# Two layers of a hybrid decoder: state maps behind the fourth mask, and three orders between compression and heads changed

## The chip, the cores and the metric

The kernel runs on one core of a Trainium2 chip. The metric is the device time of one execution in microseconds (us); the number given for a kernel is the median of its runs. The engines are TensorE (PE; its weight loads are listed as PEld), VectorE (DVE), ScalarE (ACT), GpSimd (POOL) and SyncE (SP), which only issues DMAs here.

## The reference, cut to what matters

Two layers (`DEPTH` = 2) over 256 tokens of width 1024. Each layer runs three token mixers on one projection of the normed residual, then cross-attention into 256 memory tokens, then a channel mixer (dense in layer 0, top-2-of-8 experts in layer 1).

```python
for l in range(DEPTH):
    proj = rmsnorm(h, mix_norm[l]) @ w_in[l]
    u, cq, ckv, kr, nq, nkv, ngate = jnp.split(proj, offsets, axis=-1)
    y_ssm = ssm_mixer(u, ...)      # 16 groups of a 64-dim complex state, scanned over the tokens
    y_mla = mla_mixer(cq, ckv, kr, ...)   # 6 heads; q = [q_nope, rope(q_rope)], k = [k_nope, rope(k_rope)]
    y_nsa = nsa_mixer(nq, nkv, ngate, ...) # 6 heads, three branches: compressed, selected, window
    h = h + concat(rmsnorm(y_ssm), rmsnorm(y_mla), rmsnorm(y_nsa)) @ w_out[l]
    h = h + cross_attn(h, mem, ...)
    h = h + (swiglu(...) if l % 2 == 0 else moe_swiglu(...))
# ssm_mixer: input bu = u @ (f * b), state h_t = a h_(t-1) + bu_t (complex), and
#   y = einsum(h_r, c_re) - einsum(h_i, c_im) + d * u
#   with f_r, f_i = ((a-1)/lambda), the zero-order-hold factor of each state
# nsa_compress: gelu(flat(blocks + pe) @ w1) @ w2, 15 compressed tokens per group
```

## The kernel before, in words

Everything of one layer is on one core; the tokens lie in two tiles of 128. Weights stream from HBM in chunks of 1 MB through a ring of six slots. Each fp32 chunk is used as two parts: ScalarE copies it, rounded, into an "upper" tile (`layer_chunk_upper`, L500) and VectorE subtracts that from the chunk into a "lower" tile (`layer_chunk_lower`, L504); TensorE then does three matmuls for each product (`split_product`, L480 to L482).

Each engine's instruction queue is in an order written out by hand, once for each layer (`for l in range(L)`), and it runs strictly in that order. Results go to five PSUM banks in rotation: the list `JOBS` gives the order, each job with the engine that drains it, and a matmul may write a bank once the job five places before it is drained (`wait_free`).

The stretch that the change touches lies between the last of the first seven chunks and the head loop, and comes once in each layer.

- TensorE: `vs` (chunk 6); transposes `cqT`, `ckvT`, `kwT`; `hid` (64 small matmuls, L1504); `bu0`, the input of state block 0 (`state_inputs`, L1465); `qr`, the rotary part of the queries (L1512); `qn0`, `qn1`; `bu1`; `kn0`, `kn1` (L1526); `vm0`, `vm1`; `kcv`; `bu2`; `qT`; `sc`, the scores of the compressed branch (L1555); then `state_outputs((0, 1))` (L1473), which needs the maps `cp` (`ct_ready`) and the first two rotated states of GpSimd (`state_ready`); then scores of heads 0, 1, 2 (L1575, L1577) and `oc0`, `oc1`.
- VectorE: drains of the compression's inputs `kc`; the output maps `cp` (six tensor operations of 128 x 256 which multiply `ct` by the factors `fr`, `fi`, with scratch in the tile `pt`); `hid`; `states(0)`; the rotation of `qr` into `qrow` (`rotate`, six operations of 128 x 192); `states(1)`; three small drains of `kcv`; `states(2)`; the softmax of the compressed branch; masks of scores 0, 1, 2; `oc0`, `oc1`; `memory_lower` (eight operations of 128 x 256, L2273); the lower part of chunk 7 (L504). One `states(j)` is two products from PSUM, an addition, a subtraction and two scans (L2265).
- GpSimd: for each of the eight state blocks, once VectorE's scan is done, four operations that rotate the state back (`tmpp`, L2555). In layer 0 it also builds the rotation tables by doubling until shortly before the first state.

After that comes the head loop, `for i in range(18)`, with three heads of lead: at each `i`, scores for `scored_at(i)` (head 3 at i = 0, 4 at i = 1, 5 at i = 2, then pairs), the masks on VectorE (`masked_scores`), exponentials on ScalarE, transposes `pT` (L1648), outputs. At i = 2, 6, 10, 14 (`MEMK`) a chunk of the memory's keys is multiplied: `mk0` (chunk 7) is 48 matmuls of 128 x 256 and needs all eight tiles of `memory_lower` and the lower part of chunk 7. At i = 1, 3, 5, 7, 9 a further state block enters (`STATES`), and at i = 4, 8, 13 a pair of states is put out (`STATES_OUT`). Score 5 at i = 2 stands in the bank of score 3, so it waits until mask 3 is done.

Of the kernel before, what the change touches and what calls it, by code (L numbers as in the profile page):

```python
# [21 lines left out]
ALU = mybir.AluOpType  # L22
# [7 lines left out]
P = 128  # L30
# [66 lines left out]
_job("ck", "dve")  # L97
_job("cv", "dve", 5)
_job("vs", "act", 6)
for _n, _e in (("cqT", "act"), ("ckvT", "act"), ("kwT", "act"), ("hid", "dve"), ("bu0", "dve"), ("qr", "dve"), ("qn0", "act"),  # L100
               ("qn1", "act"), ("bu1", "dve"), ("kn0", "act"), ("kn1", "act"), ("vm0", "act"),
               ("vm1", "act"), ("kcv", "dve"), ("bu2", "dve"), ("qT0", "act"), ("qT1", "act"), ("qT2", "act"), ("sc", "dve"),
               ("s0", "dve"), ("s1", "dve"), ("pcT", "act"), ("s2", "dve"), ("oc0", "dve"), ("oc1", "dve")):
    _job(_n, _e)
HEADS = 18
LEAD = 3
MEM_FIRST, MEM_VALUES = 7, 11
MEMK = {2: 0, 6: 1, 10: 2, 14: 3}
STATES = {1: 3, 3: 4, 5: 5, 7: 6, 9: 7}
STATES_OUT = {4: (2, 3), 8: (4, 5), 13: (6, 7)}  # L110
PAIR_ORDER = (0, 3, 1, 4, 2, 5)


# [83 lines left out]
def trunk(nc, x, firsts, mem, weights, lparams, consts, onehot, relb, fgain, out, scratch, biasline, routed, expert_out, mem_cols):  # L197
    with ExitStack() as ctx:
# [26 lines left out]
        ckvT = sb("ckvT", [P, T])  # L225
# [9 lines left out]
        pt = sb("pt", [P, 2, 512])  # L235
# [266 lines left out]
        def layer_chunk_lower(dve, l, c):  # L502
            dve.wait_ge(wt_upper[l], c + 1)
            dve.tensor_tensor(lower[:, c % RING, :], ring[:, c % RING, :], f32(upper_slot(c)), ALU.subtract).then_inc(wt_split[l], 1)  # L504
# [804 lines left out]
        def _(pe):  # L1309
            mm = pe.matmul  # L1310

            def finish(name, ins):

                ins.then_inc(mm_done[l] if JOBS[index(name)][2] is None else weights_used, 1)
# [108 lines left out]
            for l in range(L):  # L1423
# [37 lines left out]
                def state_inputs(j):  # L1461
                    name = f"bu{j}"
                    wait_free(pe, l, name)
                    for c in range(2):
                        ins = mm(bank(name)[:, c * T:(c + 1) * T], bt[:, j, c, :], uT[:, j // 4, :], start=True, stop=True)  # L1465
                    finish(name, ins)

                def state_outputs(pair):
                    pe.wait_ge(state_ready[l], pair[-1] + 1)
                    for c in range(2):  # L1470
                        for j in pair:
                            y = yb[32 * (j % 4):32 * (j % 4) + 32, (j // 4) * T:(j // 4 + 1) * T]
                            ins = mm(y, cp[:, c, j, :], state[j % 4][:, c, :], start=(c == 0), stop=(c == 1))  # L1473
                            if c == 1:
                                ins.then_inc(g_free[l], 1)
# [28 lines left out]
                        ins = mm(b[v * HD:(v + 1) * HD, 0:45], w1[:, v, m, :], kc[:, v, :, 2 * m:2 * m + 225:CSTRIDE],  # L1504
                                 start=(m == 0), stop=(m == NPAIR - 1))
                finish("hid", ins)
                state_inputs(0)
                wait_drained(pe, l, "cqT")
                wait_free(pe, l, "qr")
                for t in range(TT):  # L1510
                    for k in range(2):
                        ins = mm(bank("qr")[:, t * 192:(t + 1) * 192], ql[:, k, t * P:(t + 1) * P], uq[:, k, 384:576],  # L1512
                                 start=(k == 0), stop=(k == 1))
                finish("qr", ins)
                for t in range(TT):
                    wait_free(pe, l, f"qn{t}")
                    for k in range(2):
                        ins = mm(bank(f"qn{t}")[:, 0:384], ql[:, k, t * P:(t + 1) * P], uq[:, k, 0:384],
                                 start=(k == 0), stop=(k == 1))
                    finish(f"qn{t}", ins)  # L1520
# [33 lines left out]
                    for hh in range(NH // 2):  # L1554
                        ins = mm(to[:, :, hh, :], qz[:, hh, t * P:(t + 1) * P], kcT[:, :, :], start=True, stop=True)  # L1555
                finish("sc", ins)
                pe.wait_ge(ct_ready[l], 1)
                state_outputs((0, 1))

                def scores(*heads):  # L1560
                    if heads[0] == 0:
# [502 lines left out]
        def _(dve):  # L2064
            seq = [0]

            def link(ins):

                seq[0] += 1
                ins.then_inc(dve_seq, 1)  # L2070
                dve.wait_ge(dve_seq, seq[0])

            def drained(ins):
                ins.then_inc(dve_drained[l], 1)
# [5 lines left out]
            def tt(out, a, b, op):  # L2080
                return dve.tensor_tensor(out, a, b, op)  # L2081
# [79 lines left out]
            for l in range(L):  # L2161
# [46 lines left out]
                def rotate(out, x1, x2, c, s):  # L2208

                    if len(x1.shape) == 3:  # L2210
                        a, b = (rt[:, i, 0:TT * 16].rearrange("p (t n) -> p t n", t=TT) for i in range(2))
                    else:
                        a, b = (rt[:, i, :].rearrange("p (t h n) -> p t h n", t=TT, h=NH) for i in range(2))
                    tt(a, x1, c, ALU.mult)
                    link(tt(b, x2, s, ALU.mult))
                    link(tt(out[0], a, b, ALU.subtract))
                    tt(a, x2, c, ALU.mult)
                    link(tt(b, x1, s, ALU.mult))
                    return tt(out[1], a, b, ALU.add)
# [17 lines left out]
                        ins = tt(kc[64:128, v, gi, 0:255], b[:, 1:256], rows_bc[x, 1:256], ALU.mult)  # L2237
                    drained(ins)
                dve.wait_ge(lp_landed, 16)
                frb, fib = (f.unsqueeze(2).broadcast_to([P, 8, 32]) for f in (fr, fi))  # L2240
                t0 = pt[:, 0, 0:256].rearrange("p (j n) -> p j n", j=8)
                t1 = pt[:, 1, 0:256].rearrange("p (j n) -> p j n", j=8)
                tt(cp[:, 0], ct[:, 0], frb, ALU.mult)
                tt(t0, ct[:, 1], fib, ALU.mult)
                tt(cp[:, 1], ct[:, 0], fib, ALU.mult)
                link(tt(t1, ct[:, 1], frb, ALU.mult))
                tt(cp[:, 0], cp[:, 0], t0, ALU.subtract)
                dve.scalar_tensor_tensor(cp[:, 1], cp[:, 1], -1.0, t1, ALU.mult, ALU.subtract).then_inc(ct_ready[l], 1)
                def states(j):

                    wait_tile(dve, l, f"bu{j}")
                    if j == 0:
                        dve.wait_ge(ftab_ready[l], l + 1)
                    b = bank(f"bu{j}")[:, :].rearrange("p (c n) -> p c n", c=2)
                    f0, f1 = (ftab[l][c][:, j, :].unsqueeze(1).broadcast_to([P, 2, T]) for c in range(2))
                    if j >= 4:
                        dve.wait_ge(g_free[l], j - 3)
                    gg = state[j % 4]
                    tt(tmpd[:, 0:2, :], b, f0, ALU.mult)
                    drained(tt(tmpd[:, 2:4, :], b, f1, ALU.mult))  # L2260
                    settled(f"bu{j}")
                    tt(gg[:, 0, :], tmpd[:, 0, :], tmpd[:, 3, :], ALU.add)
                    link(tt(gg[:, 1, :], tmpd[:, 1, :], tmpd[:, 2, :], ALU.subtract))
                    for c in range(2):
                        ins = dve.tensor_tensor_scan(gg[:, c, :], mag[:, j:j + 1].broadcast_to([P, T]), gg[:, c, :], 0.0,  # L2265
                                                     ALU.mult, ALU.add)
                    ins.then_inc(scan_ready[l], 1)

                def memory_lower():
                    dve.wait_ge(mem_back if l else mem_kept, 16)  # L2270
                    for k in range(KD):
                        dve.wait_ge(mem_upper[l], k + 1)
                        dve.scalar_tensor_tensor(memr[:, k, :], memraw[:, k, :], cols[:, C_MEM + k:C_MEM + k + 1],  # L2273
                                                 f32(xh[:, k, :]), ALU.mult, ALU.subtract).then_inc(mem_split[l], 1)
# [3 lines left out]
                link(dve.tensor_copy(rt[:, 0, 0:1], b[:, 30:31]))  # L2278
                drained(dve.tensor_scalar(hid[:, :].rearrange("p (g n) -> p g n", g=2)[:, :, 0:NCMP],
                                          b[:, 0:30].rearrange("p (g n) -> p g n", g=2), rt[:, 0, 0:1], None, ALU.add))  # L2280
                states(0)
                settled("hid")
                wait_tile(dve, l, "qr")
                b = bank("qr")[:, 0:384].rearrange("p (t h n) -> p t h n", t=TT, h=NH)
                c, s = (x.unsqueeze(2).broadcast_to([P, TT, NH, 16]) for x in (cos2, sin2))
                drained(rotate((qrow[:, :, :, 64:80], qrow[:, :, :, 80:96]), b[:, :, :, 0:16], b[:, :, :, 16:32], c, s))
                states(1)
                wait_tile(dve, l, "kcv")
                b = bank("kcv")
# [46 lines left out]
                               bank(f"oc{t}")[:, 0:384].rearrange("p (h n) -> p h n", h=NH),  # L2336
                               csum3[:, t, :].unsqueeze(2).broadcast_to([P, NH, 64]), ALU.mult))

                memory_lower()

                def group_outputs(n):

# [17 lines left out]
                            dve.wait_ge(o_read[l], TT * n + t + 1)  # L2360
                            link(tt(to, to, x, ALU.add))

                layer_chunk_lower(dve, l, MEM_FIRST)
                for i in range(HEADS):
                    for n in scored_at(i):
                        masked_scores(n)
                    if i in MEMK:
                        layer_chunk_lower(dve, l, MEM_FIRST + MEMK[i] + 1)
                    if i in STATES:
                        states(STATES[i])  # L2370
                    if i == HEADS - LEAD - 1:
                        dve.wait_ge(g_free[l], 8)
                        for c in range(2):
                            dve.scalar_tensor_tensor(uT[:, c, :], uT[:, c, :], cols[:, C_D + c:C_D + c + 1], yb[:, c * T:(c + 1) * T],
                                                     ALU.mult, ALU.add).then_inc(ys_pre[l], 1)
                    if i in (NH, 2 * NH):
                        group_outputs(i // NH - 1)
# [492 lines left out]
```

## Time and profile before

| | us |
|---|---|
| median of 3 runs | 1680.86 |
| lowest, highest | 1677.62, 1682.14 |
| the profiled execution, whole time | 1679.73 |
| its span, first to last instruction | 1677.9 |
| PE busy | 1632.3 (97%) |
| DVE busy | 1338.6 (80%) |
| ACT busy | 1091.2 (65%) |
| POOL busy | 229.7 (14%) |
| mean granted clock of TensorE | 0.991 |

How to read it: busy time is summed over the whole span, most of which (from some 690 us on) is the expert layer, a steady stream of matmuls. The stretch of the change is at 45 to 100 us in layer 0 and at 484 to 531 us in layer 1. An idle time in brackets, as `[3.08 <-DVE small L2307]`, is what the engine waited before that instruction and what released it. PEclk is the clock that TensorE was granted, as a share of 2.4 GHz: 0.5 is the lower of its two levels, 1.2 GHz.

### The profile page before, as it was taken

To read this page: it belongs to the slowest core of one execution; us is meant where nothing else is said; L and a number is where in the kernel's file an instruction comes from. 1 tells how busy PE (TensorE), PEld (TensorE's weight loads), DVE (VectorE), ACT (ScalarE), POOL (GpSimd) and SP (SyncE) were. 2 spreads that over 40 slices of the span, in tenths; PEclk is the share of its full clock that TensorE was granted. 3 is DMA by queue.
4 is the path that set the end of the run, shared out by engine and by line. 5 is a ranking of instruction groups with operands and counts; after the bars stand their busy time and mean duration, and the time that the engine had idled before them with its cause. 6 is when DMAs were issued, how large, how long until landed. Compare 5 with 4: busy or idle time off the path is not lost.

```text
span 1677.9 us, 24224 instructions
## 1 busy us (share of the span) xinstructions
PE 1632.3 (97%) x8466; PEld 1371.8 (82%) x8466; DVE 1338.6 (80%) x1471; ACT 1091.2 (65%) x1231; POOL 229.7 (14%) x240
## 2 busy tenths in 40 slices
PE   8899999999998999999999999999999999999997
PEld 8788888888897888778888888888888888888785
DVE  7986666555668765688988988988989889889897
ACT  7545444445555554467777777777777777777775
POOL 7751001006414300320000000000000000000200
PEclk9999999999999999999999999999999999999998
DMA  9413437755430253399999999999999999999994
GB/s 392 185 51 126 157 120 312 275 179 195 168 138 30 82 181 111 138 411 377 365 379 388 372 382 375 387 380 374 381 369 383 386 375 362 385 375 362 411 384 168
DMA packets 68357, 476.95 MB, mean 284 GB/s; under 512 B 8027, under 2 KB 8161, under 8 KB 13508
## 3 DMA queue, kind: packets, MB, share of 16 engines
q1 hardware_dynamic: 62188, 451.43, 70.2%
q0 software_dynamic: 5584, 22.97, 3.5%
q10 hardware_dynamic: 520, 1.69, 0.3%
q8 instruction: 40, 0.66, 0.2%
q14 instruction: 25, 0.20, 0.0%
HBM read 463.98 MB, written 13.25 MB: 284 GB/s over the span
## 4 chain that ended last, share of the span: by engine, by line
PE 76%; DVE 9%; issue 8%; ACT 3%; POOL 2%; DMA 1%; DVEq 0%; POOLq 0%; SPq 0%; ACTq 0%
PE bank L480 23%; PE bank L482 23%; PE bank L481 23%; DVE lower L504 2%; PE bank L692 1%; DVE lp L2081 1%; ACT upper L523 1%; ACT upper L500 1%; DVE xel L1096 1%; DMA ring<-in_weights 1%; PE bank L1689 1%; DVE row L2081 1%; POOL lp L2555 1%; POOL lp L1250 1%; POOL small L2555 0%
## 5 line engine op out<-in xcount | busy, mean ns | idle before, releaser
L529 DVE TENSOR_TENSOR lower<-ring,upper 128x2048 fp32r<-128x2048 f32 x368 | 847.0, 2302 | 145.3 <-ACT upper L523 132.2
L523 ACT ACTIVATE upper<-ring 128x2048 fp32r<-128x2048 f32 x369 | 706.6, 1915 | 116.7 <-PE bank L482 104.6
L480 PE MATMUL bank<-upper,xeu 128*128 128x512 f32 x896 | 359.8, 402 | 2.1 <-DVE lower L529 1.5
L482 PE MATMUL bank<-upper,xel 128*128 128x512 f32 x896 | 350.5, 391 | 0.0
L481 PE MATMUL bank<-lower,xeu 128*128 128x512 f32 x896 | 349.5, 390 | 0.0
L480 PE MATMUL bank<-upper,htu 128*128 128x512 f32 x536 | 209.7, 391 | 3.5 <-DVE htl L1112 3.5
L482 PE MATMUL bank<-upper,htl 128*128 128x512 f32 x536 | 208.8, 389 | 0.0
L481 PE MATMUL bank<-lower,htu 128*128 128x512 f32 x536 | 208.6, 389 | 0.0
L482 PEld LDWEIGHTS bank<-upper,xel 128*128 128x128 f32 x896 | 168.2, 188 | 35.9
L480 PEld LDWEIGHTS bank<-upper,xeu 128*128 128x128 f32 x896 | 168.3, 188 | 34.9 <-DVE lower L529 2.8
L481 PEld LDWEIGHTS bank<-lower,xeu 128*128 128x128 f32 x896 | 168.7, 188 | 31.7
L504 DVE TENSOR_TENSOR lower<-ring,upper 128x2048 fp32r<-128x2048 f32 x42 | 96.7, 2302 | 61.7 <-ACT upper L500 61.3
L480 PEld LDWEIGHTS bank<-upper,htu 128*128 128x128 f32 x536 | 100.6, 188 | 28.8 <-issue 4.9
L500 ACT ACTIVATE upper<-ring 128x2048 fp32r<-128x2048 f32 x42 | 80.2, 1910 | 58.9 <-PE bank L482 58.9
L482 PEld LDWEIGHTS bank<-upper,htl 128*128 128x128 f32 x536 | 100.6, 188 | 21.1
L481 PEld LDWEIGHTS bank<-lower,htu 128*128 128x128 f32 x536 | 100.7, 188 | 20.3
L905 ACT ACTIVATE htu<-bank 128x256 fp32r<-128x256 f32 x112 | 43.4, 387 | 95.7 <-PE bank L692 95.4
L901 ACT ACTIVATE big<-bank 128x256 f32<-128x256 f32 x112 | 43.0, 384 | 59.5 <-PE bank L482 59.5
L482 PE MATMUL bank<-upper,coll 128*128 128x512 f32 (+1 forms) x208 | 77.7, 374 | 0.0
L482 PE MATMUL bank<-colr,lower 128*128 128x256 f32 x256 | 73.3, 286 | 0.0
L1197 POOL DMA_DIRECT2D memraw<-routed_rows x7 | 3.8, 551 | 488.8 <-PE bank L727 476.0
L2555 POOL TENSOR_TENSOR small<-small,cst 128x2 f32<-128x2 f32 (+2 forms) x12 | 20.7, 1724 | 365.2 <-DVE small L2087 364.9
(421 smaller groups left out, 2605.7 us busy)
## 6 DMA issues: line engine op xcount, KB each, us to landing
ring<-in_weights SPq DMA_DIRECT2D x422, 1024.0 KB, 6.3
routed_rows<-g POOLq DMA_DIRECT2D x1, 4096.0 KB, 36.7
lp<-in_lparams POOLq DMA_DIRECT2D x1, 3602.5 KB, 14.1
memraw<-routed_rows POOLq DMA_DIRECT2D x7, 512.0 KB, 8.5
expert_rows<-xk POOLq DMA_DIRECT2D x7, 512.0 KB, 7.5
lp<-in_lparams SPq DMA_DIRECT2D x1, 3552.0 KB, 21.0
attn<-in_first SPq DMA_DIRECT2D x2, 1024.0 KB, 6.6
skewed_bias<-bias_rows POOLq DMA_DIRECT2D x1, 1152.0 KB, 27.7
```

Of the source, the lines that this page charges most:

```text
L480: pe.matmul(to, x_up, w_up, start=start, stop=False, skip_group_check=True)
L481: pe.matmul(to, x_up, w_lo, start=False, stop=False, skip_group_check=True)
L482: return pe.matmul(to, x_lo, w_up, start=False, stop=stop, skip_group_check=True)
L500: act.activation(upper_slot(c), ring[:, c % RING, :], ACT.Copy).then_inc(wt_upper[l], 1)
L504: dve.tensor_tensor(lower[:, c % RING, :], ring[:, c % RING, :], f32(upper_slot(c)), ALU.subtract).then_inc(wt_split[l], 1)
L523: act.activation(upper[:, third(q), :], ring[:, q % RING, :], ACT.Copy).then_inc(done, 1)
L529: dve.tensor_tensor(lower[:, q % RING, :], ring[:, q % RING, :], f32(upper[:, third(q), :]), ALU.subtract).then_inc(done, 1)
L692: ins = pe.transpose(banks[2][:, f * P:(f + 1) * P], hr[:, i % 2, 0, f * P:(f + 1) * P], ident)
L901: act.activation(gs[:, i % 2, 0, :], banks[i % 2][:, 0:256], ACT.Silu).then_inc(m["silu"], 1)
L905: act.activation(htu[:, i % 2, 0:256], banks[2][:, 0:256], ACT.Copy).then_inc(m["ht_up"], 1)
L2081: return dve.tensor_tensor(out, a, b, op)
L2555: return pool.tensor_tensor(out, a, b, op)
```

## The change

- The job list has `qr` before `bu0`; TensorE multiplies `qr` right after `hid`, and `bu0` after it.
- VectorE rotates `qr` right after `hid`, and runs `states(0)` after that.
- The six operations of the output maps leave their place before `hid`. They become a function, `output_maps`, called in the head loop at i = 0 behind mask 3, with scratch in `tmpdf` (a part of the used-up compression weights that only VectorE writes) instead of `pt`.
- `memory_lower` and the lower part of chunk 7 move from before the head loop to behind the maps, so mask 3 comes before them. VectorE waits there for its own maps (`ct_ready`).
- TensorE's `state_outputs((0, 1))` moves from before score 0 to the end of i = 1, and the wait for the maps goes with it.

```diff
-for _n, _e in (... ("hid", "dve"), ("bu0", "dve"), ("qr", "dve"), ("qn0", "act"),
+for _n, _e in (... ("hid", "dve"), ("qr", "dve"), ("bu0", "dve"), ("qn0", "act"),
...
-STATES_OUT = {4: (2, 3), 8: (4, 5), 13: (6, 7)}
+STATES_OUT = {1: (0, 1), 4: (2, 3), 8: (4, 5), 13: (6, 7)}
...
                 def state_outputs(pair):
+                    if pair[0] == 0:
+                        pe.wait_ge(ct_ready[l], 1)
                     pe.wait_ge(state_ready[l], pair[-1] + 1)
...
                 finish("hid", ins)
-                state_inputs(0)
...
                 finish("qr", ins)
+                state_inputs(0)
...
                 finish("sc", ins)
-                pe.wait_ge(ct_ready[l], 1)
-                state_outputs((0, 1))
...
-                t0 = pt[:, 0, 0:256].rearrange("p (j n) -> p j n", j=8)
-                t1 = pt[:, 1, 0:256].rearrange("p (j n) -> p j n", j=8)
-                tt(cp[:, 0], ct[:, 0], frb, ALU.mult)
...
+                def output_maps():
+                    frb, fib = (f.unsqueeze(2).broadcast_to([P, 8, 32]) for f in (fr, fi))
+                    t0 = tmpdf[:, 0:256].rearrange("p (j n) -> p j n", j=8)
+                    t1 = tmpdf[:, 256:512].rearrange("p (j n) -> p j n", j=8)
+                    tt(cp[:, 0], ct[:, 0], frb, ALU.mult)
+                    tt(t0, ct[:, 1], fib, ALU.mult)
+                    tt(cp[:, 1], ct[:, 0], fib, ALU.mult)
+                    link(tt(t1, ct[:, 1], frb, ALU.mult))
+                    tt(cp[:, 0], cp[:, 0], t0, ALU.subtract)
+                    dve.scalar_tensor_tensor(cp[:, 1], cp[:, 1], -1.0, t1, ALU.mult, ALU.subtract).then_inc(ct_ready[l], 1)
...
-                states(0)
                 settled("hid")
                 wait_tile(dve, l, "qr")
...
                 drained(rotate((qrow[:, :, :, 64:80], qrow[:, :, :, 80:96]), b[:, :, :, 0:16], b[:, :, :, 16:32], c, s))
+                states(0)
                 states(1)
...
-                memory_lower()
...
-                layer_chunk_lower(dve, l, MEM_FIRST)
                 for i in range(HEADS):
                     for n in scored_at(i):
                         masked_scores(n)
+                    if i == 0:
+                        output_maps()
+                        dve.wait_ge(ct_ready[l], 1)
+                        memory_lower()
+                        layer_chunk_lower(dve, l, MEM_FIRST)
```

## Rows read from the trace of the kernel before

**Rows 1.** Busy time by stretch: length, PE, PEld, DVE, ACT, POOL busy (instructions), PEclk, DMA.
```profile
492.00:507.00 15.00, 12.61 (x71) 9.65 (x71) 14.13 (x27) 10.97 (x22) 8.19 (x8) 1.00 0.00 1
...
520.00:530.00 10.00, 10.00 (x66) 9.75 (x66) 6.36 (x11) 5.21 (x14) 3.94 (x4) 0.72 0.05 7
...
89.00:98.00 9.00, 9.00 (x67) 8.76 (x65) 5.89 (x11) 5.32 (x14) 5.71 (x4) 0.83 0.03 7
```
**Rows 2.** Chain that ended last, layer 0: start us, us, engine and line.
```profile
85.51 2.20 DVE lower L504
...
88.32 0.49 PE bank L1575 x2
```
**Rows 3.** Who waited for whom, 44 to 100 us: us in total, times, longest.
```profile
PE bank L1575 <- DVE small L2307: 3.1, 1, 3.1
...
PE bank L1526 <- DVE row L2081: 1.8, 1, 1.8
...
PE bank L1473 <- POOLq L2628: 1.6, 1, 1.6
```
**Rows 4.** VectorE in order of time, layer 0: start us, us, instruction, out<-in.
```profile
53.38 1.69 DVE L2081 TENSOR_TENSOR cp<-lp,small 128x256 f32<-128x256 f32 x1
...
61.64 1.28 DVE L2081 TENSOR_TENSOR lp<-bank,big 128x512 f32<-128x512 f32 x2
...
71.97 1.28 DVE L2081 TENSOR_TENSOR lp<-bank,big 128x512 f32<-128x512 f32 x2
```
**Rows 5.** TensorE in order of time, layer 0.
```profile
59.49 1.13 PE L1465 MATMUL bank<-uT,lp 128*128 128x256 f32 x4
...
89.09 0.78 PE L480 MATMUL bank<-colr,colu 128*128 128x256 f32 x1
```
**Rows 6.** TensorE in order of time, layer 1.
```profile
491.37 1.13 PE L1465 MATMUL bank<-uT,lp 128*128 128x256 f32 x4
492.34 1.46 PE L1512 MATMUL bank<-lp,ql 128*128 128x192 f32 x8
...
520.31 0.78 PE L480 MATMUL bank<-bigr,colu 128*128 128x256 f32 x1
```
**Rows 7.** VectorE in order of time, layer 1.
```profile
484.44 0.43 DVE L2081 TENSOR_TENSOR cp<-lp,small 128x256 f32<-128x256 f32 x1
...
486.25 0.42 DVE L2248 SCALAR_TENSOR_TENSOR cp<-cp,pt 128x256 f32<-128x256 f32 x1
...
492.54 0.69 DVE L2081 TENSOR_TENSOR lp<-bank,col 128x512 f32<-128x512 f32 x1 [0.61 <-PE bank L1465]
...
495.85 0.60 DVE L2081 TENSOR_TENSOR rt<-bank,cst 128x192 f32<-128x192 f32 x2
496.48 1.02 DVE L2081 TENSOR_TENSOR row<-rt 128x192 f32<-128x192 f32 x1
...
498.19 0.65 DVE L2081 TENSOR_TENSOR row<-rt 128x192 f32<-128x192 f32 x1
498.76 0.68 DVE L2081 TENSOR_TENSOR lp<-bank,col 128x512 f32<-128x512 f32 x1
...
502.88 0.68 DVE L2081 TENSOR_TENSOR lp<-bank,col 128x512 f32<-128x512 f32 x1
...
504.19 1.69 DVE L2081 TENSOR_TENSOR lp<-lp 128x256 f32<-128x256 f32 x2
505.91 1.68 DVE L2265 TENSOR_TENSOR_SCAN lp<-small,lp 128x256 f32<-128x256 f32 x2
...
516.33 2.28 DVE L504 TENSOR_TENSOR lower<-ring,colu 128x2048 fp32r<-128x2048 f32 x1
...
519.09 0.28 DVE L2305 CUSTOM_DVE_ANT_0 attn<-bank,cst 128x128 f32<-128x128 f32 x1
```
**Rows 8.** GpSimd in order of time, layer 1, state block 1.
```profile
503.45 1.28 POOL L2555 TENSOR_TENSOR lp<-g,big 128x512 f32<-128x512 f32 x1
504.81 1.64 POOL L2555 TENSOR_TENSOR g<-lp 128x256 f32<-128x256 f32 x2
```

More of the change, by code:

```diff
@@ L99 @@
 _job("vs", "act", 6)
-for _n, _e in (("cqT", "act"), ("ckvT", "act"), ("kwT", "act"), ("hid", "dve"), ("bu0", "dve"), ("qr", "dve"), ("qn0", "act"),
+for _n, _e in (("cqT", "act"), ("ckvT", "act"), ("kwT", "act"), ("hid", "dve"), ("qr", "dve"), ("bu0", "dve"), ("qn0", "act"),
                ("qn1", "act"), ("bu1", "dve"), ("kn0", "act"), ("kn1", "act"), ("vm0", "act"),
@@ L2239, in _ @@
                 dve.wait_ge(lp_landed, 16)
-                frb, fib = (f.unsqueeze(2).broadcast_to([P, 8, 32]) for f in (fr, fi))
-                t0 = pt[:, 0, 0:256].rearrange("p (j n) -> p j n", j=8)
-                t1 = pt[:, 1, 0:256].rearrange("p (j n) -> p j n", j=8)
-                tt(cp[:, 0], ct[:, 0], frb, ALU.mult)
[L2244 to L2248, printed above, removed]
+                def output_maps():
[8 more added lines that the diff above has]
+                    dve.scalar_tensor_tensor(cp[:, 1], cp[:, 1], -1.0, t1, ALU.mult, ALU.subtract).then_inc(ct_ready[l], 1)
                 def states(j):
```

## The prediction

> **What bounds the kernel now.** I read the chain of waits first, to see which engine carries the stretch, then VectorE, TensorE and GpSimd in order of time in both layers, then the list of waits. The chain runs through VectorE alone from the drains of the compression to the lower part of chunk 7, and only then through score 5 and `mk0` on TensorE [rows 2]. VectorE in order of time shows why. In layer 0 none of its lines between 53.38 and the end of that lower part, 85.51 + 2.20 = 87.71, carries an idle time [rows 2, 4]. In layer 1 it waits for `hid` and then 0.61 us for `bu0` [rows 7], and from there to 507 it has work for 14.13 of 15 us, that wait included in the gap [rows 1]. TensorE has idle times in the same stretch, 3.1, 1.8 and 1.6 us in layer 0 [rows 3]; they look like the loss, but TensorE waits there for a VectorE that never pauses, or (the 1.6) comes back in time for it. So a step counts here if it moves the moment at which VectorE hands over chunk 7. I call that moment the handover: 87.71 in layer 0, 516.33 + 2.28 = 518.61 in layer 1 [rows 2, 7]. `mk0` starts at 89.09 and 520.31 [rows 5, 6], with score 5 in between, since it waits for mask 3, which today comes after the handover.
>
> After the handover TensorE is busy for all of 89 to 98 and 520 to 530, at a granted clock of 0.83 and 0.72 [rows 1]: the idle time before it cost it the upper level for a while.
>
> **The change, part by part.**
>
> *Maps out of their old place.* In layer 0 they fill 53.38 to some 61.3, before `hid` and `states(0)` at 61.64 [rows 4]; in layer 1, without GpSimd at work, 484.44 to 486.67, that is 2.2 us [rows 7], and there VectorE then waits for `hid`, so nothing is won. In layer 0 the 7.9 us are not won either: `hid` is done on TensorE only when `bu0` starts, at 59.49 [rows 5]. What can be won is the time from there to 61.64, and the next edit decides how much of it.
>
> *`qr` before `bu0`.* The eight matmuls of `qr` take 1.46 us where `bu0` takes 1.13 [rows 6]. Layer 0: the rotation can start at 59.49 + 1.46, about 61.0. Layer 1: 491.37 + 1.46, about 492.87, where `states(0)` started at 492.54 [rows 6, 7].
>
> *Rotation before `states(0)`.* It lasted 498.76 - 495.85 = 2.91 us, with a subtraction of 1.02 and an addition of 0.65 [rows 7] while GpSimd rotated state 0. With no state rotated yet both should take about 0.31 (each product of the same size takes about 0.3: 0.60 for two, the same row group), so 2.91 - 0.71 - 0.34 = 1.86. `states(0)` is 495.85 - 492.54 = 3.31 [rows 7], as before.
>
> *`states(1)` directly behind `states(0)`.* This is the cost of the swap. It took 3.31 as well (the 4.12 from 498.76 to 502.88 [rows 7] include some 0.8 of small drains), because the rotation of `qr` had kept VectorE away while GpSimd worked. Now GpSimd's four operations on state 0 start with its first product. The nearest row is `states(2)`, which already meets GpSimd's work on state 1 [rows 8]: its additions take 1.69 and its scans 1.68 [rows 7], and the whole lasts 505.91 + 1.68 - 502.88 = 4.71. There GpSimd has a lead of one set of drains; here its first operation starts about 0.7 us later against VectorE, so about one more of its operations falls among the four of VectorE that hesitate. I take 4.71 + 0.5 = 5.2, and keep 3.31 (no collision) and 6.0 (below) as ends.
>
> *Up to `states(2)`.* Layer 0: 61.0 + 1.86 + 3.31 + 5.2 + 0.81 = 72.18, before 71.97 [rows 4]: 0.2 later. Layer 1: 492.87 + 1.86 + 3.31 + 5.2 + 0.81 = 504.05, before 502.88: 1.2 later. So the swaps win nothing in layer 0 and lose in layer 1.
>
> *Mask 3, the maps and the wait, all ahead of chunk 7.* From `states(2)` to the handover it was 87.71 - 71.97 = 15.74 and 518.61 - 502.88 = 15.73, and the work in it stays. Mask 3 comes in front: from the handover to mask 4 it is 519.09 - 518.53 (the row of 516.33 overlaps the next by 0.08) = 0.56 [rows 7]. The maps come in front too: 2.23 as in layer 1 today, since GpSimd's work on state 2 is over by then; with GpSimd active they would cost what layer 0 shows, up to 7.9. The wait for `ct_ready` is VectorE's own and costs 0 to 0.2; I take 0.05. Behind it on VectorE stand only `memory_lower` and chunk 7. New handover: 72.18 + 15.74 + 2.84 = 90.76 (+3.05) and 504.05 + 15.73 + 2.84 = 522.62 (+4.0).
>
> *What TensorE gets back.* Mask 3 is now early, so score 5 is done in the wait and `mk0` starts at the handover: 90.81 against 89.09, +1.7; 522.67 against 520.31, +2.4. Together +4.1.
>
> *`state_outputs((0, 1))` later.* Its eight matmuls go into TensorE's wait for chunk 7, which lasts some 5 us less itself and score 5; free. Behind its new wait for `ct_ready` stand score 5 and `mk0`; the first serves a mask behind the handover, the second waits for the handover anyway. If that cover were gone it would cost about 1 us per layer. What it frees, 1.6 us before score 0 [rows 3], was no time of VectorE's. Its state tiles are wanted again only by `states(4)`, at i = 3.
>
> *Banks and scratch.* The banks of `qr` and `bu0` have exchanged predecessors, both drained before `hid` ends; `kn0` and `kn1` now find theirs drained sooner (the 1.8 of [rows 3] goes), which VectorE does not notice. The scratch is no longer shared with ScalarE: no wait either way. No DMA and no queue of SP or GpSimd is moved; GpSimd's state blocks only start later. All this costs 0; what would speak is a wait in the new trace.
>
> *Clock.* TensorE's idle before `mk0` stays above 3 us, so I expect the same fall to 1.2 GHz and as long a recovery. Before, score 5 took part of the slow stretch, 88.32 to 89.09 [rows 2, 5] and about as long in layer 1; now all of it falls on `mk0`. Half of about 0.8 us in each layer, less what overlaps: +0.3 each, +0.6 in all (ends: 0, and 1.3 more if layer 0's slow stretch grew to layer 1's: 0.28 of 10 us against 0.17 of 9 [rows 1]).
>
> *Sum.* 4.1 + 0.6 = +4.7 us. Behind `mk0` TensorE leads the loop, so I let all of it through. The profiled execution took 1679.73; 1684.4 after. The median shown is 1.13 above that execution, so 1685.5 on its scale.
>
> *A rule that speaks against the change.* The rows show additions of 0.85 us each beside GpSimd, against 0.43 for an operation of the same size without it [rows 7, 8]. The Trainium skill (SBUF — State Buffer, "Who interferes with whom") says why: a VectorE operation with two SBUF inputs and a GpSimd operation that reads SBUF share one port pair, an exclusive lock held for the whole instruction, so that one blocks the other fully. By that rule, with strict turns, `states(1)` pays for every one of GpSimd's four; without the rule the swap would be cheaper by 1.9 us per layer and the sum +0.9. The trace agrees with the rule for the maps too: they took 7.9 us beside GpSimd and 2.2 without.
>
> **The rivals.**
>
> *Strict turns (slower).* `states(1)` and GpSimd's four alternate: 1.28 + 1.28 + 1.64 [rows 8] and VectorE's own four, 3.31 - 1.3 = 2.0, less the 0.2 that they overlap: 6.0 instead of 5.2, in both layers, +1.6. Sum +6.3, time 1687.1. It decides from 5.4 on, where the sum passes 5 us. For it: each of GpSimd's operations in [rows 8] is followed by a VectorE operation that had been kept waiting. Against: `states(2)` got through in 4.71.
>
> *The clock stays up.* The idle is now cut differently (state outputs and score 5 lie in it). If the fall is spared in one layer, 1.5 (0.17 of 9 us) or 2.8 us (0.28 of 10 us) [rows 1] come back, in both 4.3: time 1681.2 to 1684. Against: the longest idle stays as long as that which lost it.
>
> *TensorE's waits were the bound (faster).* Then removing 3.1 + 1.8 + 1.6 = 6.5 us in layer 0 [rows 3] and some 5.5 in layer 1 brings 12 us: 1669. Against it stands the unbroken VectorE.
>
> *The delay is swallowed later.* If the loop had slack, up to all of the 4.7 is lost in it: 1681. TensorE's full busy time behind `mk0` [rows 1] speaks against it; I count it with the clock.
>
> **How the numbers follow.** This kernel's measurement can tell 0.3%, 5.0 us, from no change. The forecast (+4.7; own range +3.5 to +5.0) has 0.40; strict turns, 0.38; a spared clock or a swallowed delay, 0.14; TensorE's waits, 0.08. Faster: the last, 0.08. Slower: strict turns and a little of the forecast's upper edge, 0.40. Same: the rest, 0.52. The range goes from the spared clock, 1681, to strict turns with a longer slow stretch, 1688.5; some 0.15 is left out, most of it on the fast side.
>
> **What would show it.** In the changed kernel's trace: `qr`'s rotation of about 1.9 us ahead of `states(0)`; `states(1)` of 4.7 to 6 us with additions over 1.5; six map operations of some 0.4 us behind mask 3; score 5 before the handover; `mk0` at about 91 and 523; TensorE idle before it for 3 us or more, at a clock that falls. It is wrong if VectorE shows idle times between `states(0)` and the handover, if `mk0` starts before 89 and 520, or if TensorE stops leading the loop behind it.

## The result: 0.43% slower

The changed kernel takes 1688.74 us (median of 6 runs, 1687.79 to 1690.24) against 1680.45 beside it: a ratio of 1.0043, 95% interval 1.0032 to 1.0053, that is 7.2 us. The two medians alone differ by 8.3 us; where kernels are compared below, the ratios count, because the kernel before, run again beside each group, has medians from 1680.45 to 1680.94. Its profiled execution took 1688.13 us, span 1686.3 against 1677.9. The forecast was 1685.5, that is +4.7, with a range of 1681 to 1688.5: the median lies 0.2 above that range; on the forecast's own scale, which starts from 1680.86, the ratio gives 1688.1, inside it. The direction of the +4.7 and its place were right, its size was 2.5 us short by the ratio (3.2 by the median). By the mark of 0.3% that the prediction set itself this is slower, to which it gave 0.40, less than the 0.52 for no change.

**Where the time is.** VectorE in order of time, changed kernel, layer 0; it answers to [rows 4] and, for the shapes of layer 1, [rows 7]:

```profile
61.40 0.62 DVE L2081 TENSOR_TENSOR rt<-bank,cst 128x192 f32<-128x192 f32 x2 [1.05 <-PE bank L1513]
...
63.38 1.28 DVE L2081 TENSOR_TENSOR lp<-bank,big 128x512 f32<-128x512 f32 x2
...
66.69 1.26 DVE L2081 TENSOR_TENSOR lp<-bank,big 128x512 f32<-128x512 f32 x2
67.98 1.84 DVE L2081 TENSOR_TENSOR g<-lp 128x256 f32<-128x256 f32 x2
69.86 2.17 DVE L2268 TENSOR_TENSOR_SCAN g<-small,g 128x256 f32<-128x256 f32 x2
71.95 0.14 DVE L2293 COPY kcT<-bank 64x16 f32<-64x16 f32 x1
...
82.77 0.56 DVE L2081 TENSOR_TENSOR row<-bank,small 128x384 f32<-128x384 f32 x1 [0.57 <-PE bank L1590]
83.77 0.56 DVE L2081 TENSOR_TENSOR row<-bank,small 128x384 f32<-128x384 f32 x1 [0.44 <-PE bank L1590]
84.42 0.29 DVE L2308 CUSTOM_DVE_ANT_0 attn<-bank,cst 128x128 f32<-128x128 f32 x1
...
84.99 0.42 DVE L2081 TENSOR_TENSOR cp<-lp,small 128x256 f32<-128x256 f32 x1
...
87.25 3.26 DVE L2276 SCALAR_TENSOR_TENSOR memr<-memraw,lp,colr 128x256 fp32r<-128x256 f32 x8
90.42 2.29 DVE L504 TENSOR_TENSOR lower<-ring,colu 128x2048 fp32r<-128x2048 f32 x1
```

The rotation (from 61.40), `states(0)` (63.38), `states(1)` (66.69, with additions of 1.84 and scans of 2.17), the maps (84.99 to 87.25) and the handover (90.42 + 2.29 = 92.71) stand in the forecast order; the handover comes 1.95 us later than the 90.76 that was forecast. What was not forecast are the two idle times before the outputs of the compressed branch (`oc0`, `oc1`), 0.57 and 0.44 us. In the kernel before, VectorE goes through both without a pause:

```profile
81.33 1.02 DVE L2081 TENSOR_TENSOR row<-bank,small 128x384 f32<-128x384 f32 x2
```

Layer 1 of the changed kernel has three such idle times, 1.87 us with the one before mask 3:

```profile
518.14 0.56 DVE L2081 TENSOR_TENSOR row<-bank,small 128x384 f32<-128x384 f32 x1 [0.58 <-PE bank L1590]
519.35 0.56 DVE L2081 TENSOR_TENSOR row<-bank,small 128x384 f32<-128x384 f32 x1 [0.65 <-PE bank L1590]
520.55 0.29 DVE L2308 CUSTOM_DVE_ANT_0 attn<-bank,cst 128x128 f32<-128x128 f32 x1 [0.64 <-PE bank L1577]
```

TensorE in order of time, changed kernel, layer 0, shows why it was late; it answers to [rows 3, 5]:

```profile
73.00 1.50 PE L1557 MATMUL bank<-kcT,attn 128*128 128x32 f32 x12 [1.42 <-DVE vbd L2081]
...
75.29 0.60 PE L1577 MATMUL bank<-attn 96*128 96x256 f32 x2
79.45 0.66 PE L1584 MATMUL bank<-cst,pc 128*96 128x128 f32 x2 [3.56 <-ACT pc L1931]
...
81.18 2.55 PE L1590 MATMUL bank<-vbd,pcs 96*128 96x384 f32 x4
...
92.81 0.36 PE L480 MATMUL bank<-colr,colu 128*128 128x256 f32 x1 [3.63 <-issue]
```

With the state outputs gone from before score 0, scores 0 and 1 are done by 75.9, and TensorE has nothing to do until the softmax of the compressed branch: 3.56 us in one piece. Behind it `oc0` and `oc1` take 2.55 us for four matmuls. That the clock is what makes them slow is told by the busy time by stretch (length; PE, PEld, DVE, ACT, POOL busy; PEclk), for the softmax and for `mk0` of each layer; it answers to [rows 1]. The last row is the softmax of layer 0 in the kernel before:

```profile
76.00:84.00 8.00, 4.55 (x13) 3.28 (x14) 6.78 (x24) 4.21 (x12) 4.34 (x5) 0.57 0.00 0
...
93.00:100.00 7.00, 7.00 (x48) 7.00 (x47) 4.07 (x13) 3.78 (x9) 3.27 (x4) 0.76 0.01 2
510.00:520.00 10.00, 7.47 (x22) 5.09 (x21) 8.44 (x26) 4.85 (x14) 5.66 (x6) 0.50 0.00 1
...
529.00:538.00 9.00, 9.00 (x59) 8.93 (x59) 6.07 (x15) 4.64 (x11) 3.97 (x4) 0.73 0.01 2
...
76.00:84.00 8.00, 7.25 (x41) 4.89 (x38) 7.79 (x29) 5.23 (x16) 4.01 (x4) 1.00 0.00 0
```

The slow stretch at `mk0` was there before (0.83 and 0.72). The one in the softmax, 0.57 and 0.50, does not stand in the one profile of the kernel before; e5, e7 and e8 below show that it can come there too.

### The profile page after: what moved, and what is told of

It reads as the page before. It is cut to its first block, busy times and chain, and to the rows that moved or that the text cites. A ratio compares the mean times of both kernels' runs of the same rounds, so it can differ in the third digit from the quotient of the medians.

```text
span 1686.3 us, 24226 instructions
## 1 busy us (share of the span) xinstructions
PE 1637.5 (97%) x8466; PEld 1375.5 (82%) x8466; DVE 1336.4 (79%) x1471; ACT 1091.3 (65%) x1231; POOL 228.2 (14%) x240
## 4 chain that ended last, share of the span: by engine, by line
PE 76%; DVE 9%; issue 8%; ACT 3%; POOL 2%; DMA 1%; DVEq 0%; POOLq 0%; SPq 0%; ACTq 0%
PE bank L480 23%; PE bank L482 23%; PE bank L481 23%; DVE lower L504 1%; PE bank L692 1%; DVE lp L2081 1%; ACT upper L523 1%; ACT upper L500 1%; DVE xel L1096 1%; DMA ring<-in_weights 1%; PE bank L1689 1%; DVE g L2268 1%; DVE g L2081 1%; POOL lp L2561 1%; POOL lp L1250 1%
```

## The experiments

Two theories. **Order and clock:** VectorE's longer list ahead of the handover gives the forecast part, and TensorE's clock falls in the new idle time, which gives the rest. **Order alone:** the clock is a bystander, the loss is in one of the reordered parts. Each time below is the median of 5 to 11 runs, with its ratio to the kernel before run beside it. "After `hid`" is measured in the profile, from VectorE's first drain of `hid` to the first matmul of `mk0`; layer 1 is compared, because the start of layer 0 differs between profiles (`hid` at 57.5 to 62.5). For the kernel before that is 520.31 - 491.49 = 28.8, for the changed one 528.92 - 495.29 = 33.6:

```profile
495.29 0.16 DVE L2281 COPY rt<-bank 128x1 f32<-128x1 f32 x1 [7.15 <-PE bank L1506]
...
528.92 0.55 PE L480 MATMUL bank<-bigr,colu 128*128 128x256 f32 x1 [3.63 <-issue]
```

The intervals in the table are about 0.1% wide to either side, 1.5 us, so differences of 1 us between kernels are not shown by the times alone.

| kernel | us | ratio, 95% interval | `mk0` after `hid`, layer 1 |
|---|---|---|---|
| changed | 1688.74 | 1.0043, 1.0032 to 1.0053 | 33.6 |
| e1 swap only | 1683.0 | 1.0017, 1.0008 to 1.0026 | 31.2 |
| e2 outputs late only | 1680.54 | 1.0002, 0.9993 to 1.0011 | 29.8 |
| e3 changed, busy in the softmax | 1684.78 | 1.0027, 1.0015 to 1.0038 | 31.5 |
| e4 changed, busy there and before `mk0` | 1682.83 | 1.0015, 1.0006 to 1.0024 | 31.5 |
| e5 before, busy before `mk0` | 1677.31 | 0.9981, 0.9971 to 0.9991 | 29.2 |
| e6 changed without the swap | 1684.68 | 1.0024, 1.0015 to 1.0033 | 31.2 |
| e7 before, mask 3 early | 1678.45 | 0.9992, 0.9982 to 1.0001 | 27.8 |
| e8 = e7, busy before `mk0`, chunk 8 earlier | 1678.1 | 0.9985, 0.9976 to 0.9994 | 28.5 |
| e9 = e6, maps behind chunk 7 | 1684.59 | 1.0021, 1.0012 to 1.0030 | 29.4 |
| e10 = e8, busy in all idle times | 1674.84 | 0.9963, 0.9949 to 0.9976 | 27.8 |
| e11 changed, busy everywhere, chunk 8 earlier | 1681.02 | 0.9999, 0.9990 to 1.0008 | 31.5 |
| e12 = e11 without the swap | 1678.51 | 0.9983, 0.9974 to 0.9992 | 30.0 |

**e1, the swap alone** (job list, TensorE's and VectorE's order; all else as before):

```diff
-                state_inputs(0)
                 finish("qr", ins)
+                state_inputs(0)
-                states(0)
                 drained(rotate((qrow[:, :, :, 64:80], ...
+                states(0)
                 states(1)
```

> The kernel before with only the swap of qr and the state block 0 (job order, TensorE's order, VectorE's order); maps and state outputs stay in their old places. My theory: states(1) now meets GpSimd's rotation of state 0 and lasts 5.3 us instead of 3.3, the rotation of qr 2.0 instead of 2.9, so chunk 7 is handed over about 0.5 us later in layer 0 and 1.6 later in layer 1, and the whole is about 2 us slower (0.1%), 3 to 4 if TensorE's longer wait before score 0 costs it the clock as well. Rival (the swap is neutral, all of the loss is in the moved maps and in mask 3): 0 to 0.5 us.

Measured: 0.17% slower, 2.9 us by the ratio, as the theory had it. VectorE and TensorE in order of time, layer 0:

```profile
70.17 2.17 DVE L2265 TENSOR_TENSOR_SCAN g<-small,g 128x256 f32<-128x256 f32 x2
...
76.84 1.92 PE L1473 MATMUL bank<-g,cp 128*32 128x256 f32 x8 [2.03 <-POOLq L2628]
...
84.72 0.56 DVE L2081 TENSOR_TENSOR row<-bank,small 128x384 f32<-128x384 f32 x1 [0.71 <-PE bank L1590]
```

The scans of `states(1)` take 2.17 where they took 1.27. The state outputs take 1.92 (1.06 at the upper clock): the clock falls here too. TensorE waited 1.57 for the compressed scores and 2.03 for GpSimd before them, where the kernel before has only 1.60 for GpSimd; but that this difference is the cause is not shown (see e7).

**e2, the state outputs alone** go to the end of i = 1; the maps stay in front:

```diff
-STATES_OUT = {4: (2, 3), 8: (4, 5), 13: (6, 7)}
+STATES_OUT = {1: (0, 1), 4: (2, 3), 8: (4, 5), 13: (6, 7)}
-                state_outputs((0, 1))
```

> The kernel before with only the state outputs of blocks 0 and 1 moved from before score 0 to the end of i = 1; maps, swap and mask 3 as before. Theory (clock): scores 0 and 1 run earlier and TensorE's idle time before the transposes of the compressed branch becomes one piece of about 3.5 us where it was 1.6 and 0.4; the granted clock falls to 0.5 there, the products oc0 and oc1 take about twice as long, and VectorE waits 1 to 2 us for them in each layer: 2 to 4 us slower in all. Rival (the moved outputs are free, as I had forecast): 0 us, no wait of VectorE for oc0 or oc1.

Measured: 0.02% slower, no difference; my 2 to 4 us were wrong. The waits themselves are in the profile, at a smaller size. TensorE and VectorE in order of time, layer 0, TensorE's idle time ahead of the softmax's transposes and the two waits behind it:

```profile
78.44 0.61 PE L1584 MATMUL bank<-cst,pc 128*96 128x128 f32 x2 [3.14 <-ACT pc L1931]
...
81.72 0.56 DVE L2081 TENSOR_TENSOR row<-bank,small 128x384 f32<-128x384 f32 x1 [0.53 <-PE bank L1590]
82.53 0.56 DVE L2081 TENSOR_TENSOR row<-bank,small 128x384 f32<-128x384 f32 x1 [0.25 <-PE bank L1590]
```

VectorE waits 0.78 us here and 0.79 in layer 1, together 1.6, in an execution of 1683.15 us, the longest of the 11; the median does not show the loss. Moving the state outputs alone therefore costs nothing that these runs can tell.

**e3, TensorE kept busy.** The changed kernel with transposes into a free corner of a PSUM bank that nobody reads:

```diff
+                def keep_busy(n):
+                    for _ in range(n):
+                        pe.transpose(banks[5][:, 384:512], ident, ident)
+                keep_busy(14)
                 wait_drained(pe, l, "kcv")
                 wait_free(pe, l, "sc")
...
                 scores(1)
+                keep_busy(24)
                 pe.wait_ge(cexp_ready[l], 1)
```

> The changed kernel with extra work on TensorE that nobody reads: 14 transposes of 128 x 128 before the compressed scores and 24 after score 1, where TensorE stands idle for 1.4 to 1.9 and for 2.5 to 3.6 us. Theory (clock): the granted clock stays at 1.0 up to the outputs of the compressed branch, VectorE's waits for oc0 and oc1 (1.0 us in layer 0, 1.9 us with mask 3 in layer 1) go, and the kernel gains about 2.9 us: some 1685.5 where the changed kernel takes 1688.7. Rival (VectorE waits for oc0 and oc1 for another reason, such as ScalarE's drain of the transposes): the waits stay, no gain, or a loss of up to 1 us from the added work.

Measured: 2.7 us below the changed kernel by the ratios (1.0043 to 1.0027; 4.0 by the two medians), in line with the 2.9 of the waits. TensorE's clock (length; busy; PEclk) in the softmax, and VectorE's two outputs, now with no idle time ahead:

```profile
76.00:80.00 4.00, 3.08 (x25) 1.00 0.00 0
80.00:84.00 4.00, 3.60 (x18) 1.00 0.02 4
```

```profile
81.44 1.02 DVE L2087 TENSOR_TENSOR row<-bank,small 128x384 f32<-128x384 f32 x2
```

Order alone falls with this run: no instruction that the result needs was touched, work was added, and more than a third of the 7.2 us went.

**e4, busy before `mk0` too:** the same with `keep_busy(28)` ahead of `pe.wait_ge(mem_split[l], KD)`.

> As the one with extra transposes before and in the compressed softmax, and 28 more in the idle time of 3.6 us before mk0. Theory (clock): mk0, 7.3 us in layer 0 and 8.1 in layer 1, comes down to the 5.8 us of mk1, so 1.5 and 2.2 us more are gained: some 6.6 us below the changed kernel, about 1682. Rival (the clock falls anyway, or the time comes back in a later wait): as without the last 28, about 1685.5.

Measured: 2 us more, not 3.7. `mk0` itself came down as expected, with the clock at 1.00 from 88 to 100; but the lower part of chunk 8 on VectorE ends no earlier (41.5 us after `hid` in layer 1, with and without the last 28), and the masks behind it stand in the same queue.

```profile
90.78 0.36 PE L480 MATMUL bank<-colr,colu 128*128 128x256 f32 x1 [0.49 <-issue]
```

**e5, the kernel before, busy before score 5** (`keep_busy(24)` at i = 2):

> The kernel before with only 24 extra transposes that nobody reads in TensorE's idle time before score 5 and mk0. Theory (clock): mk0 and score 5 run at the full clock, mk0 takes 5.8 us instead of 7.3 and 8.3, up to 4.5 us gained in all; since VectorE's lower part of chunk 8 ends at a time that this does not move, part of it comes back in the masks behind it, so 2 to 4.5 us: 1676.5 to 1679. Rival (the clock before mk0 is hidden by VectorE anyway): 0 to 1 us.

Measured: 0.19% faster, 3.2 us. The clock at `mk0` was a cost of the kernel before as well.

**e6, the changed kernel without the swap** (the reverse of e1's edit):

> The changed kernel with the swap undone (state block 0 ahead of qr on TensorE, on VectorE and in the job list); maps, mask 3 and state outputs as changed. Theory: states(1) is back at 3.3 us, so chunk 7 is handed over some 0.4 us earlier in layer 0 and 1.6 in layer 1; TensorE's wait before the compressed scores goes, so the clock falls later: 2 to 4 us less than the changed kernel, some 1685 to 1686.5, which leaves 4 to 5.5 above the kernel before for maps, mask 3 and the clock. Rival (all of the loss is the swap's): about 1681.

Measured: 4 us above the kernel before. With e1's 2.9 that makes 6.9 of the 7.2: within these intervals the swap and the rest add up. Layer 0 shows a limit that the prediction did not see. With the maps gone from their old place and the rotation behind it, `states(0)` waits for GpSimd, which is still building the rotation tables:

```profile
60.70 1.29 DVE L2081 TENSOR_TENSOR lp<-bank,big 128x512 f32<-128x512 f32 x2 [2.79 <-POOL big L2561]
```

In the kernel before, the maps lay beside this work of GpSimd and the wait did not show; so in layer 0 as well their old place was one where VectorE would have waited.

**e7, mask 3 ahead of chunk 7 alone:**

```diff
-                memory_lower()
-                layer_chunk_lower(dve, l, MEM_FIRST)
                 for i in range(HEADS):
                     for n in scored_at(i):
                         masked_scores(n)
+                    if i == 0:
+                        memory_lower()
+                        layer_chunk_lower(dve, l, MEM_FIRST)
```

> The kernel before with only mask 3 ahead of the memory's lower parts and chunk 7; maps, swap and state outputs as before. Theory: the handover comes 0.56 us later, but score 5 no longer stands between it and mk0 (1.4 and 1.7 us after it before), so mk0 starts 0.8 and 1.1 us earlier and the kernel gains 0 to 2 us (the clock's slow stretch takes a little more of mk0). Rival (what is ahead of the handover always costs its length): 1.1 us slower.

Measured: 1.3 us faster, with an interval that reaches no change; `mk0` starts 1.0 us earlier after `hid`. So the part of the change that I had counted as a gain moves `mk0` the right way; that it gains time is not shown.

This run's profile also shows the softmax's slow stretch where the change has not touched it. TensorE's state outputs in layer 0, first in the kernel before, then here, behind the same wait:

```profile
75.75 1.06 PE L1473 MATMUL bank<-g,cp 128*32 128x256 f32 x8 [1.60 <-POOLq L2628]
...
75.08 1.92 PE L1473 MATMUL bank<-g,cp 128*32 128x256 f32 x8 [1.61 <-POOLq L2628]
```

**e8, e7 with `keep_busy(18)` before `mk0`, and chunk 8's upper part earlier on ScalarE:**

```diff
                     if i in MEMK:
                         m = MEMK[i]
+                        if m == 0:
+                            wait_tile(act, l, "s5")
+                            layer_chunk_upper(act, l, MEM_FIRST + 1)
                         exponentials(i + LEAD)
-                        layer_chunk_upper(act, l, MEM_FIRST + m + 1)
+                        if m:
+                            layer_chunk_upper(act, l, MEM_FIRST + m + 1)
```

> The kernel before with mask 3 ahead of chunk 7, with 18 extra transposes in TensorE's idle time before mk0, and with ScalarE's upper part of chunk 8 ahead of the exponentials of head 5 (behind score 5), so that VectorE's lower part of chunk 8 no longer waits 2.9 us for it. Theory: mk0 starts 0.8 and 1.1 us earlier and runs at the full clock (1.5 and 2.4 us), and the masks behind it find VectorE free: 4 to 6 us below the kernel before, 1675 to 1677. Rival (the time comes back behind mk0, in the loop): 0 to 2 us.

Measured: 2.5 us, a miss. In its profile the clock in the compressed softmax is at 0.8 in both layers (length; PE, PEld, DVE, ACT, POOL busy; PEclk), where the profile of the kernel before has 1.00 in both:

```profile
76.00:84.00 8.00, 7.54 (x36) 5.16 (x33) 6.77 (x29) 4.58 (x14) 4.00 (x4) 0.82 0.00 0
504.00:512.00 8.00, 7.02 (x30) 4.63 (x30) 7.15 (x25) 3.07 (x7) 4.78 (x5) 0.79 0.01 3
```

In e5 it is 0.79 in both layers and in e7 0.85 in layer 0, though all three have the order of the kernel before in this stretch. VectorE waits there ahead of mask 0, by 0.6 to 1.1 us in each layer in which the clock fell. e10 takes that up.

**e9, the maps behind chunk 7** (e6, with `output_maps()` after the lower part of chunk 7 and the state outputs of blocks 0 and 1 at the end of i = 2):

> The changed kernel without the swap, and with the maps behind the lower part of chunk 7 instead of ahead of it; the state outputs of blocks 0 and 1 then stand at the end of i = 2, behind mk0. Theory (what stands ahead of the handover costs its length): the handover comes 2.3 us earlier in each layer than in the one with only the swap undone; 1.1 us of state outputs in each layer is given back behind mk0. So 2 to 3 us below that one (1684.7), some 1682. Rival (the maps cost little, the rest of that loss is the clock's in the compressed softmax): no change, 1684 to 1685.

Measured: 1684.59, no different from e6; a miss. `mk0` does start 1.8 us earlier after `hid` in layer 1, but it comes back behind: TensorE's state outputs now stand behind `mk0`, and VectorE's lower part of chunk 8 ends 41.7 us after `hid` where it ended at 41.2 in e6, both in layer 1. TensorE and VectorE, layer 0:

```profile
97.12 1.06 PE L1475 MATMUL bank<-g,cp 128*32 128x256 f32 x8
...
98.20 2.85 DVE L504 TENSOR_TENSOR lower<-ring,upper 128x2048 fp32r<-128x2048 f32 x1 [2.85 <-ACT upper L500]
```

So it is not the handover of chunk 7 alone that counts, but the lower part of chunk 8 as well. VectorE's 2.85 us of idle time ahead of it go to ScalarE's upper part of chunk 8, and that stands behind mask 5 of VectorE: what lengthens VectorE's list up to mask 5 still delays it, and the maps stand there in e6 and in e9.

**e10, e8 with all idle times filled** (`keep_busy(14)` before the first state outputs, 6 before the transposes of the compressed branch):

> The kernel before with mask 3 ahead of chunk 7, the upper part of chunk 8 earlier, and extra transposes in all three idle times of TensorE (14 before the first state outputs, 6 before the transposes of the compressed branch, 18 before mk0). Theory (clock): the granted clock stays at 1.0 from the compressed scores to mk0, VectorE never waits for oc0 and oc1, and 1 to 2 us more are gained than with those before mk0 alone (1678.1): 1676 to 1677, below every kernel so far. Rival (the clock in the compressed softmax costs nothing in the kernel before): no difference, 1678.

Measured: 1674.84, 0.37% below the kernel before and the fastest here. It lies 3.3 us below e8, where 1 to 2 were expected. The clock is 1.00 throughout (layer 0; length; busy; PEclk; layer 1 the same), and the lower part of chunk 8 no longer waits for ScalarE:

```profile
72.00:82.00 10.00, 9.82 (x71) 1.00 0.00 0
82.00:89.00 7.00, 6.29 (x47) 1.00 0.01 2
89.00:98.00 9.00, 9.00 (x75) 1.00 0.24 86
```

```profile
92.62 3.08 DVE L504 TENSOR_TENSOR lower<-ring,upper 128x2048 fp32r<-128x2048 f32 x1
```

**e11 and e12, the changed order at the same clock** (the changed kernel with e4's busy work and e8's edit on ScalarE; e12 with the swap undone and no busy work before the compressed scores):

> The changed kernel with the clock pinned in the same way as in the fastest so far (extra transposes in TensorE's idle times, upper part of chunk 8 earlier), so that what is left between the two is the order of VectorE's queue alone. Theory: swap 0.2 + 1.2 us and maps ahead of the handover 2 x 2.3 us, some 6 us above that one's 1674.8: 1680 to 1682. Rival (the order costs little, the clock was most of the loss): 1676 to 1678.

> The same without the swap. Theory: 1.4 us less than with it (the swap's 0.2 and 1.2 us, clock aside), 1679 to 1680.5, and 4.5 us above the fastest (the maps' 2 x 2.3). Rival (the swap costs through the clock alone): no difference to the one with it.

Measured: 1681.02 and 1678.51, the clock at 1.00 in both (length; PE, PEld, DVE, ACT, POOL busy; PEclk; layer 0 of e11, then of e12; layer 1 the same):

```profile
60.00:104.00 44.00, 41.93 (x292) 34.53 (x290) 40.76 (x98) 27.01 (x67) 19.65 (x17) 1.00 0.15 55
...
60.00:104.00 44.00, 40.74 (x279) 32.79 (x279) 40.65 (x102) 27.56 (x68) 20.64 (x19) 1.00 0.15 53
```

With e10 this weighs the orders by themselves: the swap 2.5 us (1.4 expected), the maps with the later state outputs 3.7 (4.5 expected), together 6.2; each is uncertain by some 1.5 us. All three kernels have mask 3 early. In layer 1, after `hid`, `mk0` starts at 27.8, 30.0 and 31.5: 2.2 for the maps, 1.5 for the swap. VectorE's scans, layer 0 of e11:

```profile
69.82 2.17 DVE L2279 TENSOR_TENSOR_SCAN g<-small,g 128x256 f32<-128x256 f32 x2
```

The scans of `states(1)` take 2.17 here as well: this loss comes with GpSimd's work beside them, not with the clock.

## Why the forecast was right in place and short in size

- *Maps out of the old place, `qr` first:* right. VectorE now idles before `hid`, and waits 1.05 us for `qr`; the rotation starts at 61.40 (61.0 forecast; `qr` takes 1.57, not 1.46).
- *Rotation 1.86:* 63.38 - 61.40 = 1.98, its two contended steps at 0.36 each.
- *`states(1)` 5.2:* 71.95 - 66.69 = 5.26, and 5.26 in layer 1. The choice between 4.7 and strict turns at 6.0 held; that rival, to which I gave 0.38, falls, and it is luck that its time, 1687.1, came out nearest. Two additions take 1.84 here against 0.76 without GpSimd's work beside them. The Trainium skill (SBUF — State Buffer, "Who interferes with whom") has VectorE operations with two SBUF inputs contend with GpSimd operations that read SBUF. The trace agrees that they delay one another, with these numbers; full strict turns did not come out.
- *Mask 3 and maps ahead of the handover, 2.84:* 87.25 - 84.42 = 2.83.
- *`mk0` +1.7 and +2.4:* with the clock held at 1.00 in e11, +2.7 in layer 1 (31.5 against 28.8). The changed kernel itself has +3.7 in layer 0 (92.81 against 89.09, from the start of the span) and +4.8 in layer 1 (after `hid`). The times agree with the forecast part: the 6.2 us of e10 to e12 less the 1.3 of e7's early mask leave some 4.9, an estimate, where 4.1 was forecast.
- *State outputs free, and the clock a matter of `mk0` only:* this is the step that failed. I asked who waits for the moved matmuls and found nobody, and I looked at TensorE's clock in one place; at what clock the softmax stage would run I put at nothing, without a reason. There the clock was 0.57 and 0.50, and `oc0`, `oc1` and in layer 1 mask 3 came late for VectorE, by 1.0 and 1.9 us. Idle times of VectorE between `states(0)` and the handover were my own sign of being wrong, and they came. e3, with the clock held there, gave back 2.7 us by the ratios, about the 2.5 that the forecast was short.
- *Which edit brings the clock down* stays open. That it is the place which the state outputs left is not shown: e2, which moves them alone, costs nothing; in layer 0 of the changed kernel the clock falls 0.5 to 1.0 us into the idle time of 3.56 (length; busy; PEclk, below); in layer 1 it falls at 510, before the idle time that they left (2.52 us, up to 514.81). e1 has the slow stretch with the swap alone, and e5, e7 and e8 have it with neither.

```profile
75.90:76.40 0.50, 0.00 (x0) 1.00 0.00 0
76.40:76.90 0.50, 0.00 (x0) 0.66 0.00 0
76.90:77.40 0.50, 0.00 (x0) 0.50 0.00 0
```

- *Clock at `mk0` +0.6:* `mk0` lasts 7.5 and 8.2 us, before 7.5 and 8.4, so 0 here; the clock term belonged some 15 us earlier.
- *TensorE's waits were the bound:* the waits of 1.8 and 1.6 in [rows 3] went, others came (1.42, 3.56), and nothing was gained.

What is left open: how often the kernel before has the slow stretch in the softmax, since only one execution of it was profiled, and how the loss splits exactly between order and clock. Filling TensorE's idle times in the softmax also gained 3.3 us where the state outputs stand in their old place (e8 to e10), so e3's gain need not all be an excess over the kernel before.

## What to carry to other kernels

When a change moves TensorE's idle times, ask at what clock the stages behind them will run, and not only who waits for the moved work: in these kernels a wait that was filled with small matmuls held the clock at 1.00 for the stage behind it (e3, e10). Where one engine's list is the bound, a piece of work is free only in that engine's own idle time: the maps stood in VectorE's wait for `hid` in layer 1, and out of it they cost their 2.2 us. Two state blocks that feed the same GpSimd rotation should have something else between them, as the rotation of `qr` was here.

## What the runs showed of the hardware

- Matmuls that nobody reads pay: 24 to 38 transposes per layer in idle time took 3.2 us off the kernel before (e5) and 2.7 off the changed one (e3).
- The fall can come late: in layer 1 of the changed kernel TensorE was idle for 1.90 us up to 508.36, was busy again at 1.00, and dropped to a granted 0.50 from 510 on, in the middle of score 0.

```profile
508.36 1.50 PE L1557 MATMUL bank<-kcT,attn 128*128 128x32 f32 x12 [1.90 <-DVE vbd L2081]
509.69 0.47 PE L1575 MATMUL bank<-attn 96*128 96x128 f32 x2
510.00 1.00 PE L1577 MATMUL bank<-attn 96*128 96x256 f32 x2
```

- The fall did not come in every profile: behind the same wait of 1.6 us the state outputs took 1.06 us in the kernel before and 1.92 in e7.

- VectorE's operations on two SBUF tiles pay for GpSimd's work by where they meet it: four of them (two additions and two scans) cost 3.31 - 1.3 = 2.0 us alone, 3.4 in `states(2)` [rows 7] and 4.0 in `states(1)`.
